# A hybrid diffusion step with a mixture of experts: four down pieces of the next expert staged ahead and copied in by GpSimd, result stores issued by ScalarE

## The chip, the core and the metric

The kernel runs on one core of one Trainium2 chip. The metric is the device time of one launch in microseconds (us), and the time of a kernel is the median of its runs. The kernel works in float32 throughout.

## The reference

One layer of a diffusion backbone for 128 context tokens and 512 latent tokens of width 1024. Two token mixers (a diagonal state-space model and a gated linear recurrence) run side by side, are merged by gates and projected. Then comes the part that the change touches, a mixture of 16 experts, in which each token goes to the best two experts of its best group:

```python
scores = jax.nn.sigmoid(x.astype(f32) @ router_w.astype(f32))
...
_, local = lax.top_k(in_group, TOP_K)
expert = best[:, None] * EXPERTS_PER_GROUP + local
wts = jnp.take_along_axis(scores, expert, axis=1)
wts = wts / jnp.sum(wts, axis=-1, keepdims=True)
...
def expert_block(args):
    xe, e = args
    return (jax.nn.silu(xe @ w_gate[e]) * (xe @ w_up[e])) @ w_down[e]
...
y_slot = yb[dest] * wts.reshape(-1)[order][:, None].astype(x.dtype)
return jax.ops.segment_sum(y_slot, tok, num_segments=n_tok)
```

The weighted sum is gated and added to the residual, and a last RMSNorm gives the output rows.

## The kernel before

The first half of the span computes the mixers and the router; the change leaves it alone. The router gives every token two places in a table of rows sorted by expert (`x_sorted`, in DRAM). Each expert's rows are padded to blocks of 64. Here 16 experts make 28 blocks. Expert 0 comes first, the others follow with the smallest, the largest, the second smallest, the second largest and so on, so small and large ones alternate. The order is computed on the device, and each engine reads what it needs of it from `router_ints` into registers: the number of blocks, the number less two (`LAST2`), and for the n-th expert its number and the index b of the last block of the expert before it.

**A block on TensorE** (L2044 to L2080) has eight gate/up passes and eight down steps. Pass f multiplies the block by a 128-column piece of gate and of up (64 matmuls of 64 columns). ScalarE takes Silu of the gate part from PSUM (L880), VectorE multiplies it by the up part into `act_t` (L1527). The two PSUM buffers of a pass alternate, so pass f waits for product f - 2 (`prod_ready`). Down step f multiplies `act_t` by down piece f in four matmuls of 512 columns. After down step 4 TensorE turns the next block's x, which ScalarE copies out of PSUM (L867).

**Weights.** One expert is 24 pieces of 512 KB in 24 slots: gate, up and down for each f. SyncE fills them (L493, L495 and L500) in one queue: for each next expert first the 16 gate/up pieces, each pair when pass f of block b is done (`gu_done`), then the 8 down pieces, each when down step f of block b is done (`down_done`). There is one set of slots, so nothing of an expert can be fetched before the last block of the expert ahead of it.

**Results.** VectorE copies the block's result from PSUM to `y_block` (L1531). GpSimd waits for that and stores it in two halves to `y_sorted` (L603). The loop runs over 35 possible blocks, the stored ones being those below `LAST2`; the rounds above do nothing. The last two blocks (26 and 27) are not stored: VectorE scales them into `y_last` and TensorE adds them to their tokens by a matmul at the end (L2096).

**The way back.** When all stores have landed, GpSimd gathers the two rows of each token from `y_sorted`, for five chunks c of 128 tokens, two indirect transfers each (L616), into three pairs of buffers `gathered`. A pair is used again when VectorE says `got_used`. VectorE adds them by `add_gathered` in 20 parts, four per chunk (two scalings, two additions). Six parts stand behind the products of block 26, ahead of its `y_last` products; eight stand one each behind the products of block 27; six more follow, ahead of the `y_last` products of block 27.

**ScalarE's loop** per block: eight Silu, the copy of x, the load of the block after next (L883). A table load stands ahead of the first Silu of each round.

## Time and profile before

| | us |
|---|---|
| median of 3 runs | 1486.16 |
| lowest and highest run | 1480.58, 1499.79 |
| profiled execution | 1485.09 |
| its span | 1483.2 |
| TensorE busy | 1366.2 (92%) |
| VectorE busy | 456.2 (31%) |
| ScalarE busy | 270.5 (18%) |
| GpSimd busy | 117.1 (8%) |

The span is the time from the first to the last instruction of the profiled execution; busy time is the sum of an engine's instructions. The mixture-of-experts blocks begin at 779 us and end at 1457 us, so they are almost half of the span. Behind them come the last sums, the last norm and the output, 26 us. An engine's idle time says what released it: `<-DMA` is a transfer that landed, `<-issue` that the profile shows nothing it waited for. Line numbers (L493) are those of the kernel before. The granted clock is 1.00 where TensorE runs at 2.4 GHz and 0.50 where it runs at 1.2.

### The profile page before, as it was taken

How to read it: one execution, taken by the hardware profiler on the slowest of the kernel's cores; microseconds unless marked ns; L12 is line 12 of the kernel's file. 1: busy time of each engine (PE TensorE's matmuls, PEld its weight loads, DVE VectorE, ACT ScalarE, POOL GpSimd, SP SyncE). 2: the span in 40 equal slices, each digit the busy share in tenths (PEclk: the TensorE clock that was granted, in tenths of full speed). 3: DMA queues.
4: the chain of work that ended last, by engine and by line, in shares of the span. 5: the costliest groups of instructions: out<-in, count | busy, mean ns of one | idle time of the engine just before them, and what ended most of it. 6: DMA issues, size and time to landing. Idle time of an engine off the chain costs nothing.

```text
span 1483.2 us, 47643 instructions
## 1 busy us (share of the span) xinstructions
PE 1366.2 (92%) x20952; PEld 1018.4 (69%) x20953; DVE 456.2 (31%) x1072; ACT 270.5 (18%) x509; POOL 117.1 (8%) x191
## 2 busy tenths in 40 slices
PE   5999999978999999999829999999999999999995
PEld 3698778756786666754617787767768686868682
DVE  4793850483623211114370011101101010101056
ACT  3305012252133000001201111111111111111112
POOL 0052412100000000000020000000000000000020
PEclk9899999999999999999858999999999999999998
DMA  7369713335420211401399916925949999999894
GB/s 303 140 169 369 131 53 86 85 129 207 143 88 29 86 57 43 198 17 69 121 367 335 383 27 256 401 93 187 394 155 354 374 367 354 378 349 388 340 388 172
DMA packets 87852, 318.33 MB, mean 215 GB/s; under 512 B 11473, under 2 KB 11857, under 8 KB 87537
## 3 DMA queue, kind: packets, MB, share of 16 engines
q1 hardware_dynamic: 72144, 268.50, 47.7%
q0 software_dynamic: 13104, 41.00, 9.4%
q10 hardware_dynamic: 2544, 7.95, 2.0%
q8 instruction: 47, 0.77, 0.2%
q14 instruction: 13, 0.10, 0.0%
HBM read 282.25 MB, written 33.06 MB: 213 GB/s over the span
## 4 chain that ended last, share of the span: by engine, by line
PE 74%; DMA 10%; DVE 6%; SPq 5%; issue 3%; ACT 2%; DVEq 0%; ACTq 0%
PE ps L2080 20%; PE ps L1609 11%; PE ps L2067 10%; PE ps L1597 9%; DMA expert_w<-in_w_down 9%; PE ps L1979 5%; PE ps L2015 5%; SPq L500 5%; PE ps L1701 2%; PE ps L1784 2%; PE ps L2044 1%; PE ps L1964 1%; DMA weight_ring<-in_stream 1%; PE ps L1624 1%; PE ps L1670 1%
## 5 line engine op out<-in xcount | busy, mean ns | idle before, releaser
L2080 PEld LDWEIGHTS ps<-x_block_t,expert_w 128*64 128x64 f32 x14336 | 429.7, 139 | 41.7 <-issue 36.0
L2080 PE MATMUL ps<-x_block_t,expert_w 128*64 128x64 f32 x14336 | 434.4, 224 | 20.3 <-DMA expert_w<-in_w_up 8.5
L2067 PE MATMUL ps<-expert_w,act_t 128*64 128x512 f32 x896 | 210.7, 599 | 5.7 <-DMA expert_w<-in_w_down 5.4
L1609 PE MATMUL ps<-h_t,weight_ring 128*128 128x320 f32 x640 | 179.0, 436 | 0.2 <-DMA weight_ring<-in_stream 0.2
L1609 PEld LDWEIGHTS ps<-h_t,weight_ring 128*128 128x128 f32 x640 | 121.6, 192 | 54.3 <-issue 7.7
L1527 DVE TENSOR_TENSOR act_t<-silu_tmp,ps 128x64 f32<-128x64 f32 x208 | 45.9, 221 | 364.5 <-ACT silu_tmp L880 364.5
L1597 PE MATMUL ps<-h_t,weight_ring 128*128 128x320 f32 x512 | 145.4, 447 | 2.7 <-ACT h_t L661 2.7
L2067 PEld LDWEIGHTS ps<-expert_w,act_t 128*64 128x64 f32 x896 | 58.2, 137 | 112.3 <-issue 108.6
L1597 PEld LDWEIGHTS ps<-h_t,weight_ring 128*128 128x128 f32 x512 | 100.1, 197 | 45.2 <-issue 7.1
L880 ACT ACTIVATE silu_tmp<-ps 128x64 f32<-128x64 f32 x224 | 50.0, 223 | 418.4 <-PE ps L2080 418.4
L1531 DVE COPY y_block<-ps 128x512 f32<-128x512 f32 x26 | 18.0, 691 | 199.5 <-PE ps L2067 199.5
L603 POOL DMA_DIRECT2D y_sorted<-y_block x52 | 27.5, 529 | 610.6 <-DVE y_block L1531 608.2
L2015 PE MATMUL ps<-w_out_sb,merged 128*128 128x512 f32 x160 | 69.3, 593 | 1.7 <-DVE merged L1343 1.7
L2015 PEld LDWEIGHTS ps<-w_out_sb,merged 128*128 128x128 f32 x160 | 30.2, 190 | 39.0 <-issue 39.0
L867 ACT ACTIVATE x_block_t<-ps 128x512 f32<-128x512 f32 x29 | 17.3, 597 | 180.3 <-PE ps L2044 180.3
L1624 PE MATMUL ps<-weight_ring,c_silu 128*32 128x128 f32 x768 | 27.7, 293 | 18.9 <-DMA weight_ring<-in_stream 14.3
L635 ACT ACTIVATE gates<-ps 128x640 f32<-128x640 f32 x16 | 11.2, 703 | 169.3 <-PE ps L1609 169.3
L880 ACT ACT_TABLE_LOAD x28 | 35.9, 1283 | 13.7 <-issue 13.7
L1624 PEld LDWEIGHTS ps<-weight_ring,c_silu 128*32 128x32 f32 x768 | 21.5, 116 | 24.1 <-issue 20.0
L590 POOL DMA_INDIRECT x_sorted<-h,router_ints x10 | 10.3, 1033 | 336.4 <-DVE router_ints L1450 333.7
L1701 PEld LDWEIGHTS ps<-weight_ring,h_t 128*128 128x128 f32 x320 | 35.9, 192 | 0.2
L1979 PE MATMUL ps<-y_hg,weight_ring 128*128 128x320 f32 x128 | 35.9, 434 | 0.0
(337 smaller groups left out, 1198.3 us busy)
## 6 DMA issues: line engine op xcount, KB each, us to landing
expert_w<-in_w_gate SPq DMA_DIRECT2D x128, 512.0 KB, 10.4
expert_w<-in_w_up SPq DMA_DIRECT2D x128, 512.0 KB, 11.8
expert_w<-in_w_down SPq DMA_DIRECT2D x128, 512.0 KB, 15.2
weight_ring<-in_stream SPq DMA_DIRECT2D x98, 512.0 KB, 5.0
x_sorted<-zero POOLq DMA_DIRECT2D x18, 512.0 KB, 14.2
x_block<-x_sorted ACTq DMA_DIRECT2D x30, 256.0 KB, 5.5
y_sorted<-y_block POOLq DMA_DIRECT2D x52, 128.0 KB, 5.5
y_sorted<-zero POOLq DMA_DIRECT2D x10, 512.0 KB, 26.1
```

The lines of the kernel that those rows point to most:

```text
L500: sp.dma_start(w_slot[3 * f + 2][:, :, :], w_down[bass.ds(e, 1), f, :, :, :] .rearrange("a p k c -> p (a k) c")).then_inc(dn_in[f], 16)
L880: nc.scalar.activation(silu[:, f % 2, :], ps[:, f % 2, 0:MB], ACT.Silu).then_inc(silu_ready, 1)
L1527: vec.tensor_tensor(act_t[:, f, :], silu[:, f % 2, :], ps[:, 2 + f % 2, 0:MB], ALU.mult)\
L1597: last = mm(pair(job)[:, a, :], w[:, k, :], h_t[:, k, a * HALF:(a + 1) * HALF], start=(k == 0), stop=(k == KD - 1))
L1609: last = mm(pair(job)[:, a, :], w[:, k, :], h_t[:, k, a * HALF:(a + 1) * HALF], start=(k == 0), stop=(k == KD - 1))
L1624: last = mm(pair_flat(job)[rows, 0, j * P:(j + 1) * P], csil[:, k, :], w[:, k, :], start=(k < 4), stop=(k >= 4))
L1701: last = mm(pair_flat(job)[:, 0, m * P:(m + 1) * P], h_t[:, k, c * P:(c + 1) * P], ring[:, slots[m], k, :], start=(k == 0), stop=(k == KD ...
L1784: last = mm(pair(job)[:, g2, i * NB + lo:i * NB + hi], lhs, rhs, start=False, stop=(i == 3 and ri == 1 and lo > 0), skip_group_check=True)
L1979: last = mm(bank(job)[:, 0:HALF], br[:, 4 * w + k, :], y[:, k, a * HALF:(a + 1) * HALF], start=(k == 0), stop=(k == 3))
L2015: last = mm(bank(job), merged[:, k, c * P:(c + 1) * P], wo[:, k, 512 * half:512 * half + 512], start=(k == 0), stop=(k == KD - 1))
L2067: last = mm(ps[MB * half:MB * half + MB, 4, :], act_t[:, f, :], w_slot[3 * f + 2][:, 4 * half:4 * half + 4, :].rearrange("p k c -> p (k c) ...
L2080: last = mm(ps[cols, 2 * w + f % 2, 0:MB], w_slot[3 * f + w][:, k, cols], x_blk_t[:, k, :], start=(k == 0), stop=(k == KD - 1))
```

## The change

Four buffers of 128x1024 (`staged`, the third lying in `small_params`) take down pieces 4 to 7 of the next expert. SyncE sends these four first, each when the staged piece of the expert before has been copied into its slot (`slot_filled`), and then the 16 gate/up pieces and down pieces 0 to 3 as before. GpSimd copies staged piece s into the slot of down piece 4 + s when it has landed and down step 4 + s of block b is done. TensorE's down steps 4 to 7 wait for the copy and not for the transfer. The two stores of a block's result go from GpSimd to ScalarE, which issues them behind the load of the block after next; its loop ends with the stored blocks, and blocks 26 and 27 are written out behind it. The gathers use two pairs of buffers in place of three.

```diff
+STAGED = 4
...
-        got += [sm[:, b_at:b_at + D], at("gathered5", ring0 + 12288, [P, D])[:, :]]
+        stage = [at("staged0", end, [P, D])[:, :], at("staged1", end + 4096, [P, D])[:, :], sm[:, b_at:b_at + D],
+                 at("staged3", ring0 + 12288, [P, D])[:, :]]
+        assert end + 8192 <= top[0] and len(stage) == STAGED
...
+            sp.wait_ge(zeroed, ZEROED)
+            sp.wait_ge(y_zeroed, 32)
+            sp.wait_ge(pick_turned, 1)
             with sp.Fori(1, EXPERTS) as n:
                 b = sp.value_load(rint[0:1, bass.ds(n + START, 1)], min_val=0, max_val=NBLK)
                 e = sp.value_load(rint[0:1, bass.ds(n + EXPERT, 1)], min_val=0, max_val=EXPERTS - 1)
+                for s in range(STAGED):
+                    sp.wait_ge(slot_filled, n * STAGED + (s + 1 - STAGED))
+                    sp.dma_start(stage[s], w_down[bass.ds(e, 1), KF - STAGED + s, :, :, :]
+                                 .rearrange("a p k c -> p (a k c)")).then_inc(stage_in[s], 16)
+                sp.wait_ge(gu_done, b * KF + 1)
+                sp.sem_inc(gate_free, 1)
                 for f in range(KF):
 
-                    sp.wait_ge(gu_done, b * KF + (f + 1))
+                    if f > 0:
+                        sp.wait_ge(gu_done, b * KF + (f + 1))
                     sp.dma_start(w_slot[3 * f][:, :, :], w_gate[bass.ds(e, 1), f, :, :, :]
                                  .rearrange("a p k c -> p (a k) c")).then_inc(gu_in[f], 16)
                     sp.dma_start(w_slot[3 * f + 1][:, :, :], w_up[bass.ds(e, 1), f, :, :, :]
                                  .rearrange("a p k c -> p (a k) c")).then_inc(gu_in[f], 16)
-                for f in range(KF):
+                for f in range(KF - STAGED):
 
                     sp.wait_ge(down_done, b * KF + (f + 1))
...
+            for s in range(STAGED):
+                pool.wait_ge(dn_in[KF - STAGED + s], 16)
+                pool.sem_inc(slot_filled, 1)
+            with pool.Fori(1, EXPERTS) as n:
+                b = pool.value_load(rint[0:1, bass.ds(n + START, 1)], min_val=0, max_val=NBLK)
+                for s in range(STAGED):
+                    f = KF - STAGED + s
+                    pool.wait_ge(stage_in[s], n * 16)
+                    pool.sem_inc(stage_full, 1)
+                    pool.wait_ge(down_done, b * KF + (f + 1))
+                    pool.sem_inc(slot_free, 1)
+                    nc.gpsimd.tensor_copy(w_slot[3 * f + 2][:, :, :].rearrange("p k c -> p (k c)"), stage[s])\
+                        .then_inc(slot_filled, 1)
             stored = pool.value_load(rint[0:1, LAST2:LAST2 + 1], min_val=EXPERTS - 2, max_val=NBLK - 2)
-            with pool.Fori(0, NBLK) as i:
-                with pool.If(i < stored):
-
-                    pool.wait_ge(y_stored, i * 32 + 32)
-                    pool.sem_inc(y_free, 1)
-                    pool.wait_ge(y_copied, i + 2)
-                    for half in range(2):
-                        pool.dma_start(y_sorted[bass.ds(i * MB, MB), 512 * half:512 * half + 512],
-                                       y_blk[MB * half:MB * half + MB, :]).then_inc(y_stored, 16)
-                pool.nop()
             pool.wait_ge(y_stored, stored * 32 + 32)
             pool.sem_inc(blocks_done, 1)
             pool.wait_ge(blocks_done, 1)
 
             for c in range(CH):
-                if c == 2:
-                    pool.wait_ge(pick_turned, 1)
-                if c >= 3:
-                    pool.wait_ge(got_used, c - 2)
+                if c >= 2:
+                    pool.wait_ge(got_used, c - 1)
                 for j in range(2):
-                    pool.indirect_dma_start(out=got[2 * (c % 3) + j], out_offset=None, in_=y_sorted,
+                    pool.indirect_dma_start(out=got[2 * (c % 2) + j], out_offset=None, in_=y_sorted,
                                             in_offset=bass.IndirectOffsetOnAxis(ap=dest(c, j), axis=0))\
...
+            last2 = act.value_load(rint[0:1, LAST2:LAST2 + 1], min_val=EXPERTS - 2, max_val=NBLK - 2)
...
+            act.wait_ge(y_zeroed, 32)
+            act.sem_inc(y_stored, 32)
...
-                with act.If(i < blocks):
+                with act.If(i < last2):
                     for f in range(KF):
                         act.wait_ge(gu_done, i * KF + f + 1)
                         nc.scalar.activation(silu[:, f % 2, :], ps[:, f % 2, 0:MB], ACT.Silu).then_inc(silu_ready, 1)
                     act.wait_ge(xt_done, i + 2)
                     copy_x()
                     act.dma_start(x_blk[0:MB, :], x_sorted[bass.ds(i * MB + 2 * MB, MB), :]).then_inc(x_blk_in, 16)
+                    act.wait_ge(y_copied, i + 2)
+                    for half in range(2):
+                        act.dma_start(y_sorted[bass.ds(i * MB, MB), 512 * half:512 * half + 512],
+                                      y_blk[MB * half:MB * half + MB, :]).then_inc(y_stored, 16)
                 act.nop()
-            act.wait_ge(x_blk_in, blocks * 16 + 32)
+            for u in range(2):
+                for f in range(KF):
+                    act.wait_ge(gu_done, last2 * KF + (u * KF + f + 1))
+                    nc.scalar.activation(silu[:, f % 2, :], ps[:, f % 2, 0:MB], ACT.Silu).then_inc(silu_ready, 1)
+                act.wait_ge(xt_done, last2 + (u + 2))
+                copy_x()
+                act.dma_start(x_blk[0:MB, :], x_sorted[bass.ds(last2 * MB + (u + 2) * MB, MB), :]).then_inc(x_blk_in, 16)
+            act.wait_ge(x_blk_in, last2 * 16 + 64)
...
-                row = got[2 * (c % 3) + j]
+                row = got[2 * (c % 2) + j]
...
-                    dve.wait_ge(y_free, i + 1)
+                    dve.wait_ge(y_stored, i * 32 + 32)
...
-                        pe.wait_ge(dn_in[f], e * 16 + 16)
+                        if f < KF - STAGED:
+                            pe.wait_ge(dn_in[f], e * 16 + 16)
+                        else:
+                            pe.wait_ge(slot_filled, e * STAGED + (f + 1 - (KF - STAGED)))
```

ScalarE, around the end of one round and the beginning of the next (the last two rows are the head of the loop). Before:

```order
L880 ACTIVATE silu_tmp<-ps 128x64 [waits gu_done]
L881 REGISTER_ALU
L867 ACTIVATE x_block_t<-ps 128x512 [waits xt_done]
L883 ISA
L883 DMA x_block<-x_sorted 64x1024
L877 UNCONDITIONAL_BRANCH
L876 REGISTER_ALU
L876 COMPARE_AND_BRANCH
...
L880 ACT_TABLE_LOAD
L880 ACTIVATE silu_tmp<-ps 128x64 [waits gu_done]
```

Now:

```order
L886 ACTIVATE x_block_t<-ps 128x512 [waits xt_done]
L904 ISA
L904 DMA x_block<-x_sorted 64x1024
L907 ISA [waits y_copied]
L907 DMA y_sorted<-y_block 64x512
L907 ISA
L907 DMA y_sorted<-y_block 64x512
L898 UNCONDITIONAL_BRANCH
L897 REGISTER_ALU
L897 COMPARE_AND_BRANCH
...
L901 ACT_TABLE_LOAD
L901 ACTIVATE silu_tmp<-ps 128x64 [waits gu_done]
```

The wait for `y_copied` and the two stores now stand between the load of x and the next round's table load and first Silu.

GpSimd, from the end of its loop to the gathers. Before, the loop holds the stores:

```order
L601 REGISTER_ALU [waits y_stored]
L603 ISA [waits y_copied]
L603 DMA y_sorted<-y_block 64x512
...
L596 REGISTER_ALU
L596 COMPARE_AND_BRANCH
L606 ISA
L616 DMA gathered_174<-y_sorted,router_ints 128x1024 [waits y_stored,blocks_done]
```

Now it holds the copies, each with a wait for its down step:

```order
L622 ISA [waits stage_in0]
L624 COPY expert_w_158<-staged_178 128x1024 [waits down_done]
...
L622 REGISTER_ALU [waits stage_in3]
L624 COPY expert_w_167<-staged_180 128x1024 [waits down_done]
L616 REGISTER_ALU
L616 COMPARE_AND_BRANCH
L626 TENSOR_LOAD router_ints
L626 ISA x2
L627 ISA
L635 DMA gathered_174<-y_sorted,router_ints 128x1024 [waits y_stored,blocks_done]
...
L635 DMA gathered_174<-y_sorted,router_ints 128x1024 [waits got_used]
```

The first gather follows the last copy of the last expert, and from the third chunk on (the gather that waits for `got_used`) a pair of buffers has to come free.

## Rows read from the trace of the kernel before

**Rows 1.** Page, busy time by engine: us (share of the span) x instructions.
```profile
PE 1366.2 (92%) x20952; PEld 1018.4 (69%) x20953; DVE 456.2 (31%) x1072; ACT 270.5 (18%) x509; POOL 117.1 (8%) x191
```

**Rows 2.** Stretches: from:to, length, busy us (x instructions) by engine, granted clock, DMA share, GB/s.
```profile
830.79:854.85 24.06, 23.23 (x554) 17.38 (x551) 2.85 (x10) 3.66 (x10) 1.05 (x2) 1.00 0.91 343
877.50:900.09 22.59, 22.59 (x555) 17.71 (x553) 2.45 (x9) 3.66 (x10) 1.05 (x2) 1.00 0.10 23
945.27:972.80 27.53, 24.57 (x555) 17.65 (x551) 2.83 (x10) 3.66 (x10) 1.05 (x2) 1.00 0.96 364
1331.69:1404.74 73.05, 69.80 (x1657) 53.17 (x1657) 7.38 (x28) 10.99 (x30) 3.16 (x6) 1.00 0.95 366
1404.74:1431.63 26.89, 24.40 (x552) 19.39 (x554) 8.73 (x15) 3.66 (x10) 8.50 (x9) 0.94 0.92 345
```

**Rows 3.** Timeline of TensorE: start us, us, engine, line, operation, [idle before <-releaser].
```profile
915.02 4.46 PE L2067 MATMUL ps<-expert_w,act_t 128*64 128x512 f32 x20
...
958.44 2.08 PE L2080 MATMUL ps<-x_block_t,expert_w 128*64 128x64 f32 x64 [0.47 <-DMA expert_w<-in_w_up]
...
961.00 2.08 PE L2080 MATMUL ps<-x_block_t,expert_w 128*64 128x64 f32 x64 [0.47 <-DMA expert_w<-in_w_up]
...
966.13 1.08 PE L2067 MATMUL ps<-expert_w,act_t 128*64 128x512 f32 x4 [0.20 <-DMA expert_w<-in_w_down]
...
1397.81 1.08 PE L2067 MATMUL ps<-expert_w,act_t 128*64 128x512 f32 x4 [0.20 <-DMA expert_w<-in_w_down]
```

**Rows 4.** Timeline of SyncE's queue, weight loads being issued.
```profile
902.30 0.35 SPq L493 DMA_DIRECT2D expert_w<-in_w_gate  x1
...
943.08 1.04 SPq L495 DMA_DIRECT2D expert_w<-in_w_up  x1
```

**Rows 5.** GpSimd's instructions grouped by line and shape: busy us, mean ns.
```profile
L547 POOL MEMSET zero<- 128x512 f32 x1 | 0.5, 544 | 0.0
...
L536 POOL CAST masks<-masks_f 128x160 uint8<-128x160 f32 x1 | 0.3, 317 | 55.1 <-DMA masks_f<-in_masks 55.1
```

**Rows 6.** Timeline of VectorE around the start of block 5.
```profile
900.39 0.69 DVE L1531 COPY y_block<-ps 128x512 f32<-128x512 f32 x1 [7.27 <-PE ps L2067]
902.42 0.22 DVE L1527 TENSOR_TENSOR act_t<-silu_tmp,ps 128x64 f32<-128x64 f32 x1 [1.34 <-ACT silu_tmp L880]
```

**Rows 7.** Timeline of ScalarE around the start of block 5.
```profile
897.72 0.48 ACTq L883 DMA_DIRECT2D x_block<-x_sorted  x1
898.66 1.28 ACT L880 ACT_TABLE_LOAD   x1 [0.49 <-issue]
902.17 0.22 ACT L880 ACTIVATE silu_tmp<-ps 128x64 f32<-128x64 f32 x1 [2.23 <-PE ps L2080]
```

**Rows 8.** Timelines of VectorE and TensorE in block 26.
```profile
1410.90 0.35 DVE L1538 TENSOR_TENSOR act_t<-silu_tmp,ps 128x64 f32<-128x64 f32 x2 [5.86 <-issue]
...
1411.18 12.96 PE L2080 MATMUL ps<-x_block_t,expert_w 128*64 128x64 f32 x384 [2.49 <-DVE act_t L1538]
```

**Rows 9.** Timeline of ScalarE behind its loop over the blocks.
```profile
1457.82 1.28 ACT L886 ACT_TABLE_LOAD   x1 [3.33 <-issue]
1459.11 0.20 ACT L886 ACTIVATE row_rms<-constants 128x1 f32<-128x1 f32 x1
```

**Rows 10.** Timeline of GpSimd in block 26, the first and sixth gather.
```profile
1411.34 1.00 POOL L616 DMA_INDIRECT gathered<-y_sorted,router_ints  x1 [4.52 <-POOLq L607]
...
1417.64 0.94 POOL L616 DMA_INDIRECT gathered<-y_sorted,router_ints  x1 [0.30 <-issue]
```

**Rows 11.** Instructions on the gathered rows: us from issue to landing.
```profile
DMA to landing us min/median/max: 7.0/8.8/11.3
```

**Rows 12.** DMA issues by line: what, engine, count, median us to landing.
```profile
x_sorted<-h,router_ints POOLq DMA_INDIRECT x10, 4.8
```

**Rows 13.** Timeline of VectorE in blocks 26 and 27.
```profile
1424.58 2.47 DVE L1506 SCALAR_TENSOR_TENSOR gathered<-gathered,router_tiles,gate_row 128x1024 f32<-128x1024 f32 x2
...
1435.16 0.22 DVE L1538 TENSOR_TENSOR act_t<-silu_tmp,ps 128x64 f32<-128x64 f32 x1 [0.23 <-DVE y_last L1519]
...
1457.05 2.81 DVE L1519 TENSOR_TENSOR y_last<-ps,gate_row 64x512 f32<-64x512 f32 x4 [0.81 <-PE ps L2067]
```

More of the change, by code:

```diff
@@ L279, in hybrid_step @@
         dn_in = [sem(f"dn_in{s}") for s in range(KF)]
+        stage_in = [sem(f"stage_in{s}") for s in range(STAGED)]
+        stage_full = sem("stage_full")
+        slot_free = sem("slot_free")
+        slot_filled = sem("slot_filled")
+        gate_free = sem("gate_free")
         route_ready = sem("route_ready")
@@ L393, in hybrid_step @@
         IN_MERGE = 12
+        Y_ZERO = (EXPERTS - 2) * MB
+        ZEROED = 16 * ((X_ROWS + P - 1) // P + (Y_ROWS - Y_ZERO + P - 1) // P - 2)
         H2_JOBS = "T0 T1 L0 T2 L1 T3 L2 T4 L3 L4".split()
@@ L554, in _ @@
                 pool.dma_start(y_sorted[r:r + n, :].rearrange("r (h d) -> r h d", h=2), bc(zero[0:n, :], 1, 2))\
-                    .then_inc(zeroed if r < Y_ROWS - 2 * P else y_stored, 16)
+                    .then_inc(zeroed if r < Y_ROWS - 2 * P else y_zeroed, 16)
             pool.wait_ge(zeroed, ZEROED)
-            pool.wait_ge(y_stored, 32)
+            pool.wait_ge(y_zeroed, 32)
             pool.wait_ge(kc_ready, 1)
@@ L863, in _ @@
             act.wait_ge(route_ready, 1)
-            blocks = act.value_load(rint[0:1, TOTAL:TOTAL + 1], min_val=EXPERTS, max_val=NBLK)
+            last2 = act.value_load(rint[0:1, LAST2:LAST2 + 1], min_val=EXPERTS - 2, max_val=NBLK - 2)
             def copy_x():
```

4 lines of the change are left out of this document (1 added, 3 removed).

## The prediction, made before the changed kernel ran

> **What bounds the kernel now.** I read the page first: TensorE is busy for 92% of the span [rows 1], so only its gaps and whatever prolongs them can move the time. Then I read the table of stretches over the mixture-of-experts stage. A block that nothing holds up takes 22.59 us (gate/up 14.93, down and the turning of the next x block 7.66), at a granted clock of 1.00 [rows 2]. The stage runs 28 blocks, numbered here 0 to 27; large and small experts alternate. Blocks 7, 12, 16, 19, 22 and 25, each the first block of a large expert behind a one-block expert, take about 27.5 us instead. The six triples that end in them (5 to 7, 10 to 12, 14 to 16, 17 to 19, 20 to 22, 23 to 25) last 72.8 us on average, the last of them 73.05, against 3 x 22.59 = 67.8 [rows 2].
>
> The timeline of TensorE tells why. In block 7 its gate/up passes start 2.56 us apart (958.44, 961.00) instead of 1.87, each on the arrival of a pair of weight pieces, so a piece of 512 KB costs 1.28 us. Then down piece 3 starts on its arrival at 966.13, and pieces 4, 5 and 7 come late too; the block ends at 972.80 [rows 2, 3]. The transfer engines work at a share of 0.96 there [rows 2]. The reason is in SyncE's queue: from 902.30 on [rows 4] it sends two whole experts, 48 pieces, one behind the other, since the small expert holds the slots for one block only.
>
> **The change, part by part.** (a) *Staging.* What leaves the burst? Follow the order of SyncE's queue from 902.30: 16 gate/up pieces and 4 down pieces of the small expert; now 4 staged pieces of the next, large expert (their buffers come free when Pool has copied the small expert's pieces, in block 5); then its 16 gate/up and its down pieces 0 to 3. The small expert's last four pieces were fetched in an idle stretch, but the large expert's last four now stand ahead of its gate/up. The last gate/up piece is thus number 40 of the burst as before, and down piece 3 number 44 as before. The waits up to 966.13 stay; what goes is what stands behind. From there to the end of the block took 6.67 us, and 6.93 in the last of the six (1397.81 to 1404.74) [rows 2, 3]; the six sum to 40.3. Without waits it is 5.0: down piece 3 of an undisturbed block starts at about 915.02 + 3 x 0.88 = 917.7, and that block ends at 900.09 + 22.59 = 922.68 [rows 2, 3]. Gain: 40.3 - 6 x 5.0 = **-10.1 us**. Block 2 loses its excess of 24.06 - 22.59 = 1.47 us as well [rows 2].
>
> Pool (GpSimd) makes 60 copies of 128x1024. The trace has none; 1024 elements cost 1.1 us by the memset (0.544 for 512) and 2.0 by the cast (0.317 for 160) [rows 5]. I take 1.5, between the two, as a copy both reads and writes but the cast's time holds a fixed part. They lie under TensorE's work, the slots being wanted a block later. SyncE waits for them ahead of the next expert's gate/up, but it then still has queued pieces for many us. Only a copy of some 4 us would let the engines run dry.
>
> (b) *Stores from ScalarE.* This part speaks against the change. Once per block ScalarE now waits for VectorE's copy of the result (block 5: 900.39 + 0.69 = 901.08 [rows 6]), issues two stores, goes round its loop, loads its table and only then does the first Silu. Before, the load ran at 898.66, ahead of the block, and the first Silu started at 902.17 [rows 7]. An issue on its queue takes 0.48, and from an issue's start to the table load are 0.94 us [rows 7]. So: 901.08, some 0.15 for the wait (the SyncE row at 902.30 stands 0.13 behind the Silu that waits for the same pass [rows 4, 7]), 0.53 for the first store with its register step, 0.94, 1.28 for the table: Silu at 903.98, product 0.25 later [rows 6, 7], TensorE's third pass 0.28 behind that, as in block 26 (1410.90 to 1411.18) [rows 8]. That is 904.5, where it is due at 900.09 + 3.73 = 903.8. I take **+0.7 us per block**. Low end 0, if the lag is hidden; high end +1.8, if each issue costs what SyncE pays on a full queue (1.04 instead of 0.48) [rows 4]. ScalarE's own issues stayed at 0.48 among SyncE's, so the low side is nearer. In the triples the delay vanishes: TensorE would need 67.8 + 3 x 0.7 = 69.9, the transfers 72.8 - 1.7 = 71.1. It counts in blocks 3, 4, 8, 9 and 13: **+3.5**. Blocks 1 and 2: 1.4 - 1.47 = **-0.1**.
>
> The table load is 1.28 us in this trace and the next instruction starts 0.01 us behind its end (1457.82 + 1.28, then 1459.11) [rows 9]. The Trainium skill ("ScalarE: Activation LUTs", What ACT_TABLE_LOAD costs) adds about 1.38 us of drain to every switch, 2.66 in all. By that the estimate would be +2.1 per block and the sum about +43 us instead of the one below; the row shows no such time, since the drain, if there is one, lies ahead of the load.
>
> (c) *Block 26.* ScalarE's loop now ends with the stored blocks, so it makes its 9 empty rounds ahead of block 26. Seven such rounds took 3.33 us, 0.47 each [rows 9]. From its start T: 0.3 + 0.69 + 0.15 + 0.53 + 0.94 to the table load as in (b), 4.2 for the rounds, 1.28 for the load, 0.53 to the third pass: T + 8.6. Before, VectorE's own empty rounds let it start at T + 6.4 (1411.18 less 1404.74) [rows 2, 8]. **+2.2 us**; the clock falls there already.
>
> (d) *The tail, the largest term.* Pool did the gathers from 1411.34 [rows 10], inside block 26. Now they stand behind the copies of the last expert, and these wait for the down passes of block 26, up to its end. Let t count from the start of block 27 (1431.63 before) [rows 2]. Last copy done at 1.5; about 1.0 for loop end and register load (no row; between the 0.3 between two gathers and all of 4.5 idle before the first, nearer the first, as no empty rounds are left) [rows 10]. Gathers at 2.5 and 3.8, since six took 6.3 + 1 us [rows 10]. They landed in 7.0 to 11.3 us under full transfer load [rows 11]; the scatters of the same size before the stage took 4.8 [rows 12]. For the first pair I take 7.0, as the last weights are still landing: data at 10.8. VectorE does six parts and four y_last products before the first product of block 27; from 1424.58 to 1435.16 that was 10.6 us [rows 13]. So the first product is at 21.4 and the third pass at 21.7, where 3.7 was due. Gate/up from there took 12.96 us in block 26 after a stop, partly at the lower clock [rows 8]: done at 34.6; down at 42.3. With two buffer pairs instead of three, the last gather waits for part 11 of VectorE, which stands behind the sixth product (31.4): part done at 32.8, second gather issued at 34.2, landed at 39.0 with 4.8, four parts (5.0) until 44.0. Then the last y_last products, which started at 1457.05, t = 25.4 [rows 13]. **+18.6 us**; low end +15.3 (4.8 throughout, copy 1.1, no restart), high end +30 (11.3 throughout). Behind it nothing changes.
>
> **Sum:** -10.1 + 3.5 - 0.1 + 2.2 + 18.6 = +14.1 us on the profiled execution's 1485.1, 1499.2; that execution lies 1.1 under the median of 1486.2, so I say **1500 us**.
>
> **Rivals.** *R1, ScalarE on the path:* its store issues or its table load cost more than their rows say, and every block starts late. With +1.8 per block: blocks 3, 4, 8, 9, 13 +9.0, blocks 1 and 2 +2.1, the triples become bound by TensorE at 67.8 + 5.4 = 73.2, +0.4 each, so +2.4 and no gain; block 26 +3.3; tail +18.6: +35.4, 1521 us. It decides above 1.1 us per block, where 67.8 + 3d passes 71.1. For it: the first Silu of a block could start only 1.1 us later today (903.8 - 0.53 - 902.17), less than one table load lasts [rows 7]. Against: short and steady issues [rows 7]. By the drain of the Trainium skill it would be some 1529.
>
> *R2, not slower:* the burst really shrinks by four pieces ahead of the gate/up, 5.1 us at 1.28, and the lag of ScalarE is hidden. Then each triple falls to 67.8: -30; block 2 -1.5; block 26 +1.5; tail +18.6: -11.4, 1475 us. It decides if in block 7 the waits from 953 to 961 go. For it: four of the 48 pieces do leave the burst. Against: the order of the queue, told above.
>
> *R3, a mild tail:* the gathers land in 4.8 and nothing else of (b): 15.3 + 1.5 - 10.1 - 1.5 = +5.2, 1491 us. *R4, a hard tail:* 11.3 us per gather, 30 - 10.1 + 3.5 - 0.1 + 2.2 = +25.5, 1512 us.
>
> **How the numbers follow.** Chances: forecast 0.50 (1495 to 1506), R1 0.15, R2 0.07, R3 0.13, R4 0.15. The range 1486 to 1519 leaves out R2 and about half of R1. A change of 2%, 29.7 us, is about what a measurement of this kernel can tell from none, so faster means under 1456 and slower over 1516. Faster needs more than R2 gives: 0.02. Slower is most of R1 and the end of R4: 0.14. The rest, 0.84, is within 2%; the forecast itself is about 1% slower.
>
> **What would show it.** Blocks 7, 12, 16, 19, 22, 25: passes still 2.56 us apart on arrivals, no wait from down piece 4 on, no issue gap behind. Block 3 or 8: a wait of about 0.7 us for act_t ahead of the third pass, with the table load inside the block. Block 27: a gap of some 18 us ahead of the third pass, waiting for act_t, the first gather behind the last copy, the granted clock at half afterwards. I am wrong if gathers start inside block 26, if the down copies hold a pass of TensorE, or if the stretch from 1457.05 on grows.

## The result, and the profile after

The changed kernel takes **1502.54 us** (median of 19 runs, 1495.88 to 1507.85), where the kernel before takes 1489.20 (19 runs, 1480.58 to 1500.49). The ratio is 1.0085, with a 95% interval of 1.0069 to 1.0102. It is slower, by 13 us and well under 2%; the prediction said 1500, 14.1 over the kernel before, whose median of three runs stood at 1486.16 then. The profiled execution took 1502.08 us, its span is 1500.3.

TensorE, VectorE and ScalarE do what they did [rows 1]; GpSimd has the copies. From the page (busy us by engine; then a group with its count, busy us, mean ns and idle time ahead):

```profile
PE 1364.2 (91%) x20952; PEld 1024.4 (68%) x20953; DVE 454.1 (30%) x1072; ACT 266.4 (18%) x508; POOL 151.7 (10%) x200
...
L624 POOL COPY expert_w<-staged 128x1024 f32<-128x1024 f32 x45 | 46.8, 1041 | 604.5 <-PE ps L2102 604.5
```

**The stage, stretch by stretch.** From the starts of the blocks on TensorE's timeline, in us:

| stretch | before | after | measured | predicted |
|---|---|---|---|---|
| blocks 1 and 2 | 46.65 | 47.11 | +0.5 | -0.1 |
| blocks 3, 4, 8, 9, 13 | 113.1 | 117.5 | +4.4 | +3.5 |
| six triples | 436.8 | 428.9 | -7.9 | -10.1 |
| block 26 | 26.89 | 28.77 | +1.9 | +2.2 |
| start of block 27 to its y_last products | 25.42 | 44.62 | +19.2 | +18.6 |
| from there to the end | 26.15 | 20.76 | -5.4 | 0 |

These sum to +12.7, in line with the medians. The two spans differ by 17.1. The other 4.4 us lie ahead of the second block: 3.4 ahead of the stage, where both kernels do the same, and 1.0 in block 0. The profiled executions of this document vary there by more than that: the stage begins at 776 to 784 us in the four kernels without staging and at 782 to 787 in the six with it. So I don't ascribe it to the change, though a few us ahead of the stage aren't excluded.

The table of stretches of the changed kernel has the columns of [rows 2]. Its rows are an undisturbed block, the first triple, the last triple, block 26, block 27, and the end:

```profile
883.25:906.75 23.50, 22.80 (x554) 17.79 (x552) 2.37 (x9) 3.56 (x10) 0.00 (x0) 1.00 0.09 22
906.75:978.67 71.92, 69.09 (x1658) 53.44 (x1656) 7.11 (x27) 10.68 (x30) 8.09 (x8) 1.00 0.98 372
1334.51:1406.15 71.64, 69.08 (x1658) 53.44 (x1656) 7.11 (x27) 10.67 (x30) 8.09 (x8) 1.00 0.98 373
1406.15:1434.92 28.77, 24.36 (x555) 19.34 (x552) 2.37 (x9) 3.56 (x10) 2.41 (x3) 0.94 0.80 294
1434.92:1479.54 44.62, 24.51 (x556) 19.14 (x554) 28.45 (x33) 3.87 (x11) 13.27 (x12) 0.81 0.55 182
1479.54:1500.30 20.76, 10.77 (x40) 4.01 (x36) 15.47 (x19) 7.11 (x15) 0.00 (x0) 0.75 0.31 126
```

The undisturbed block is 0.91 longer than its counterpart of 22.59 in [rows 2]; the transfer engines are at 0.09 in it, so transfers aren't the reason. In block 27 TensorE works for 24.51 us of 44.62.

**A block's start on ScalarE**, to be held against [rows 7] (block 5 starts at 906.75 here). Then VectorE and TensorE in the same block:

```profile
904.39 0.52 ACTq L904 DMA_DIRECT2D x_block<-x_sorted  x1
907.92 1.15 ACTq L907 DMA_DIRECT2D y_sorted<-y_block  x2
909.53 1.28 ACT L901 ACT_TABLE_LOAD   x1 [4.70 <-issue]
910.82 0.34 ACT L901 ACTIVATE silu_tmp<-ps 128x64 f32<-128x64 f32 x2
```

```profile
907.07 0.69 DVE L1563 COPY y_block<-ps 128x512 f32<-128x512 f32 x1 [7.28 <-PE ps L2102]
911.08 0.35 DVE L1559 TENSOR_TENSOR act_t<-silu_tmp,ps 128x64 f32<-128x64 f32 x2 [3.32 <-ACT silu_tmp L901]
```

```profile
906.75 3.90 PE L2115 MATMUL ps<-x_block_t,expert_w 128*64 128x64 f32 x128
911.36 11.42 PE L2115 MATMUL ps<-x_block_t,expert_w 128*64 128x64 f32 x384 [0.70 <-DVE act_t L1559]
```

The result's copy ends at 907.76. Behind it on ScalarE stand both stores, the round of the loop, the table load, and only then the first Silu, so two passes are done before one product is. The third pass starts 4.61 us into the block; 3.73 is where it was due.

**The end of the triple.** TensorE, blocks 6 and 7:

```profile
953.77 3.90 PE L2115 MATMUL ps<-x_block_t,expert_w 128*64 128x64 f32 x128
958.37 9.56 PE L2115 MATMUL ps<-x_block_t,expert_w 128*64 128x64 f32 x320 [0.70 <-DVE act_t L1559]
968.40 2.08 PE L2115 MATMUL ps<-x_block_t,expert_w 128*64 128x64 f32 x64 [0.47 <-DMA expert_w<-in_w_up]
970.31 3.02 PE L2102 MATMUL ps<-expert_w,act_t 128*64 128x512 f32 x12
973.54 1.94 PE L2102 MATMUL ps<-expert_w,act_t 128*64 128x512 f32 x8 [0.20 <-DMA expert_w<-in_w_down]
```

Against [rows 3]: the waits for the last gate/up piece and for down piece 3 are still there, and the two starts are 5.14 us apart, as they were (961.00 to 966.13). Behind down piece 3 nothing waits. Ahead of the last pass the waits are gone too, though: each block of the triple takes 0.91 us longer, and the pieces come in time. Over the six triples the wait for down piece 3 stands in all, the one for the last gate/up piece in three.

**The tail.** GpSimd, then VectorE, then TensorE, around block 27, which starts at 1434.92:

```profile
1435.52 1.04 POOL L624 COPY expert_w<-staged 128x1024 f32<-128x1024 f32 x1
1436.89 1.00 POOL L635 DMA_INDIRECT gathered<-y_sorted,router_ints  x1 [0.33 <-issue]
...
1468.81 1.17 POOL L635 DMA_INDIRECT gathered<-y_sorted,router_ints  x1 [0.30 <-issue]
```

```profile
1445.83 2.48 DVE L1538 SCALAR_TENSOR_TENSOR gathered<-gathered,router_tiles,gate_row 128x1024 f32<-128x1024 f32 x2 [17.87 <-DMA gathered<-y_sorted,router_ints]
...
1456.41 0.22 DVE L1570 TENSOR_TENSOR act_t<-silu_tmp,ps 128x64 f32<-128x64 f32 x1 [0.23 <-DVE y_last L1551]
...
1474.40 2.48 DVE L1538 SCALAR_TENSOR_TENSOR gathered<-gathered,router_tiles,gate_row 128x1024 f32<-128x1024 f32 x2 [0.84 <-DMA gathered<-y_sorted,router_ints]
```

```profile
1456.68 12.63 PE L2115 MATMUL ps<-x_block_t,expert_w 128*64 128x64 f32 x384 [17.86 <-DVE act_t L1570]
...
1479.22 5.40 PE L2131 MATMUL ps<-y_last,last_tokens_t 64*128 64x512 f32 x16 [2.25 <-issue]
```

The first gather starts right behind the last copy, at 1436.89, where the kernel before had it in block 26 [rows 10]. VectorE waits 17.87 us for it, and TensorE 17.86 for the products queued behind VectorE's six parts. In the first 2 us behind that gap the granted clock is 0.50, in the next 2 it is 0.82 and then 1.00; the six passes take 12.63 us, where 11.42 are enough at 1.00 (block 5). The last row is the surprise: TensorE's last stage follows its down steps after 2.25 us. Before, that was 4.40:

```profile
1455.93 1.08 PE L2067 MATMUL ps<-expert_w,act_t 128*64 128x512 f32 x4 [0.16 <-DMA expert_w<-in_w_down]
1461.42 6.06 PE L2096 MATMUL ps<-y_last,last_tokens_t 64*128 64x512 f32 x16 [4.40 <-issue]
```

### The profile page after: what moved, and what is told of

Same layout as the page of the kernel before. It is cut to its first block, busy times and chain, and to the rows that moved or that the text cites. A ratio compares the mean times of both kernels' runs of the same rounds, so it can differ in the third digit from the quotient of the medians.

```text
span 1500.3 us, 47865 instructions
## 1 busy us (share of the span) xinstructions
PE 1364.2 (91%) x20952; PEld 1024.4 (68%) x20953; DVE 454.1 (30%) x1072; ACT 266.4 (18%) x508; POOL 151.7 (10%) x200
## 4 chain that ended last, share of the span: by engine, by line
PE 73%; DMA 9%; DVE 6%; issue 5%; ACT 2%; ACTq 2%; SPq 1%; POOL 1%; DVEq 0%; POOLq 0%
PE ps L2115 17%; PE ps L2102 12%; PE ps L1641 11%; PE ps L1629 9%; DMA expert_w<-in_w_down 7%; PE ps L2011 5%; PE ps L2047 5%; PE ps L1733 2%; PE ps L1816 2%; ACTq L907 2%; PE ps L2076 1%; DVE y_block L1563 1%; DMA weight_ring<-in_stream 1%; PE ps L1656 1%; SPq L520 1%
## 5 line engine op out<-in xcount | busy, mean ns | idle before, releaser
L2115 PEld LDWEIGHTS ps<-x_block_t,expert_w 128*64 128x64 f32 x14336 | 432.0, 140 | 65.1 <-DVE act_t L1570 22.6
L2102 PE MATMUL ps<-expert_w,act_t 128*64 128x512 f32 x896 | 205.7, 596 | 1.4 <-DMA expert_w<-in_w_down 1.2
L624 POOL COPY expert_w<-staged 128x1024 f32<-128x1024 f32 x45 | 46.8, 1041 | 604.5 <-PE ps L2102 604.5
L901 ACT ACTIVATE silu_tmp<-ps 128x64 f32<-128x64 f32 x208 | 43.7, 223 | 285.6 <-PE ps L2115 285.3
L901 ACT ACT_TABLE_LOAD x26 | 33.4, 1283 | 117.7 <-issue 117.7
L608 POOL DMA_INDIRECT x_sorted<-h,router_ints x10 | 10.3, 1030 | 337.6 <-DVE router_ints L1482 334.9
L1656 PEld LDWEIGHTS ps<-weight_ring,c_silu 128*32 128x32 f32 x768 | 21.5, 116 | 24.2 <-issue 17.3
```

Of the source, the lines that this page charges most:

```text
L624: nc.gpsimd.tensor_copy(w_slot[3 * f + 2][:, :, :].rearrange("p k c -> p (k c)"), stage[s])\
L901: nc.scalar.activation(silu[:, f % 2, :], ps[:, f % 2, 0:MB], ACT.Silu).then_inc(silu_ready, 1)
L1656: last = mm(pair_flat(job)[rows, 0, j * P:(j + 1) * P], csil[:, k, :], w[:, k, :], start=(k < 4), stop=(k >= 4))
L2102: last = mm(ps[MB * half:MB * half + MB, 4, :], act_t[:, f, :], w_slot[3 * f + 2][:, 4 * half:4 * half + 4, :].rearrange("p k c -> p (k c) ...
L2115: last = mm(ps[cols, 2 * w + f % 2, 0:MB], w_slot[3 * f + w][:, k, cols], x_blk_t[:, k, :], start=(k == 0), stop=(k == KD - 1))
```

## The experiments

Ratios are to the kernel before, run on the same chip in the same session, with 95% intervals. The changed kernel stands at 1.0085 on that scale; the kernel before stood at 1488.4 in the session of experiments 1 to 4 and at 1489.2 in that of 5 to 8, so kernels of different sessions are compared by their ratios. Triples are the mean of the six; "tail" is block 27 from its start to its last y_last products, "end" what follows.

| | us | ratio | one block | triples | block 26 | tail | end |
|---|---|---|---|---|---|---|---|
| before | 1489.2 | 1 | 22.6 | 72.8 | 26.9 | 25.4 | 26.2 |
| changed | 1502.5 | 1.0085 | 23.5 | 71.5 | 28.8 | 44.6 | 20.8 |
| stores_only | 1492.1 | 1.0024 | 23.5 | 73.0 | 28.1 | 24.8 | 24.7 |
| gathers_ahead | 1487.8 | 0.9986 | 23.5 | 71.4 | 29.3 | 28.5 | 19.4 |
| table_load_out | 1492.3 | 1.0024 | 22.6 | 70.9 | 26.1 | 46.2 | 19.5 |
| large_down_ahead_of_staged | 1496.2 | 1.0057 | 23.5 | 70.6 | 29.6 | 44.9 | 20.6 |
| both_repairs | 1480.3 | 0.9944 | 22.6 | 71.2 | 26.1 | 33.3 | 21.3 |
| both_and_order | 1468.4 | 0.9873 | 22.6 | 69.1 | 25.4 | 33.4 | 21.6 |
| two_pairs | 1487.0 | 1.0001 | 22.6 | 73.0 | 25.4 | 32.1 | 23.2 |
| no_empty_rounds | 1483.0 | 0.9970 | 22.6 | 72.7 | 25.4 | 29.5 | 19.5 |

**1. The stores alone (stores_only).** The kernel before, with the stores on ScalarE, and neither staging nor copies. Against the changed kernel this takes out, among others:

```diff
-                    sp.wait_ge(slot_filled, n * STAGED + (s + 1 - STAGED))
...
-            with pool.Fori(1, EXPERTS) as n:
...
-                    nc.gpsimd.tensor_copy(w_slot[3 * f + 2][:, :, :].rearrange("p k c -> p (k c)"), stage[s])\
-                        .then_inc(slot_filled, 1)
...
-                row = got[2 * (c % 2) + j]
+                row = got[2 * (c % 3) + j]
```

> The kernel before with one part of the change: the result stores issued by ScalarE, nothing staged, three pairs of gather buffers. Theory (the tail is made by the copies that stand ahead of the gathers, the stores cost about 0.9 us per block that nothing else hides): blocks 3, 4, 8, 9, 13 at 23.5 us, the six triples unchanged at 72.8 since their transfers set the end, block 26 about +1.9, first gather still inside block 26 and block 27 at about 25.4. Sum 5 x 0.9 + 1 + 1.9 = +7 us, ratio to before about 1.005. Rival (the stores move the tail, for instance because the last store lands late): gathers behind block 26 and the ratio near 1.017. Rival (ScalarE's lag is nothing without the copies): ratio 1.000.

Measured: 1492.12 us, 1.0024 (1.0004 to 1.0043). TensorE in block 5 of this kernel:

```profile
907.42 3.90 PE L2082 MATMUL ps<-x_block_t,expert_w 128*64 128x64 f32 x128
912.02 11.42 PE L2082 MATMUL ps<-x_block_t,expert_w 128*64 128x64 f32 x384 [0.70 <-DVE act_t L1529]
```

The same 0.70 without one copy on GpSimd: the lag belongs to the stores. It shows in three of the five single blocks in full (23.51) and hardly in the other two (22.79, 22.85). Those two follow a triple whose last down pieces came late; there TensorE starts the block after an idle moment (0.54 us for block 8), which the staging takes away. The triples stay at 73.0: bound by transfers, they absorb the lag, as step (b) said. The first gather is in block 26 again, at 1418.96, and the tail is 24.8. So the stores cost 3.9 us in this trace, where I expected 7 (3.0 single blocks, 0.5 blocks 1 and 2, 1.3 triples, 1.2 block 26, less 2.1 behind), and the other nine of the change's 12.7 come with the staging and what was moved for it. Staging without the move of the stores wasn't run.

**2. Gathers ahead (gathers_ahead).** The changed kernel; the gathers of chunks 0 and 1 stand ahead of the last expert's four copies:

```diff
-            with pool.Fori(1, EXPERTS) as n:
-                b = pool.value_load(rint[0:1, bass.ds(n + START, 1)], min_val=0, max_val=NBLK)
+            def fill(n, b):
...
+            with pool.Fori(1, EXPERTS - 1) as n:
+                fill(n, pool.value_load(rint[0:1, bass.ds(n + START, 1)], min_val=0, max_val=NBLK))
...
+                if c == 2:
+                    fill(EXPERTS - 1, pool.value_load(rint[0:1, EXPERTS - 1 + START:EXPERTS + START], min_val=0,
+                                                      max_val=NBLK))
```

> The changed kernel with one edit on GpSimd: the first four gathers (chunks 0 and 1) are issued ahead of the copies of the last expert. Theory (the tail of +19 us is the wait of these gathers for the copies): the gap of 17.9 us ahead of the third pass of block 27 goes, some 2 to 4 us of VectorE's waits stay because only two pairs of buffers are left, and the stretch behind the last y_last products stays at 20.8, or grows as TensorE's empty rounds come back. About -16 us against the changed kernel, ratio to before about 0.998. Rival (two pairs of buffers are what makes the tail late): the gap moves into block 27 and most of the 19 us stay, ratio 1.008.

Measured: 1487.82 us, 0.9986 (0.9962 to 1.0009). The tail falls from 44.6 to 28.5. TensorE in block 27:

```profile
1438.25 3.90 PE L2120 MATMUL ps<-x_block_t,expert_w 128*64 128x64 f32 x128
1443.38 5.82 PE L2120 MATMUL ps<-x_block_t,expert_w 128*64 128x64 f32 x192 [1.23 <-DVE act_t L1575]
1451.04 5.82 PE L2120 MATMUL ps<-x_block_t,expert_w 128*64 128x64 f32 x192 [1.84 <-DVE act_t L1575]
```

A wait of 17.86 us has become 1.23 and 1.84. That shows the order of GpSimd's queue as the main cause of the change's loss: 16.1 of the 19.2 us in the tail. What the two pairs of buffers have in the other 3 no run of the change shows. With that one term undone the kernel can't be told from the one before.

**3. The table load out of the loop (table_load_out).** The changed kernel; ScalarE's block 0 is written out ahead of its loop, and the loop then has no table load at its head:

```diff
+            block_of(0, slice(2 * MB, 3 * MB), slice(0, MB))
+            with act.Fori(1, NBLK) as i:
+                with act.If(i < last2):
+                    block_of(i, bass.ds(i * MB + 2 * MB, MB), bass.ds(i * MB, MB))
```

> The changed kernel with ScalarE's first block written out ahead of its loop, so that no table load stands in the loop; waits and stores are where they were. Theory (the lag per block is two stores and a table load of 1.28 us behind the wait for y_block; without the load the path has time to spare): blocks 3, 4, 8, 9, 13 back to 22.6 us, blocks 1 and 2 together 45.2 to 46, triples 71.1 as the transfers still set their end, block 26 about -1.3. About -9 us, ratio to before about 1.0025. Rival (the wait and the two stores alone are too long): blocks stay at 23.0 or more, ratio 1.006 or above.

Measured: 1492.26 us, 1.0024 (0.9995 to 1.0053). ScalarE and TensorE in block 5 (start 903.88):

```profile
905.04 1.16 ACTq L907 DMA_DIRECT2D y_sorted<-y_block  x2
906.68 0.22 ACT L900 ACTIVATE silu_tmp<-ps 128x64 f32<-128x64 f32 x1 [4.72 <-PE ps L2115]
```

```profile
903.88 15.10 PE L2115 MATMUL ps<-x_block_t,expert_w 128*64 128x64 f32 x512
...
959.61 2.08 PE L2115 MATMUL ps<-x_block_t,expert_w 128*64 128x64 f32 x64 [0.59 <-DVE act_t L1559]
962.16 2.08 PE L2115 MATMUL ps<-x_block_t,expert_w 128*64 128x64 f32 x64 [0.47 <-DMA expert_w<-in_w_up]
964.73 2.08 PE L2115 MATMUL ps<-x_block_t,expert_w 128*64 128x64 f32 x64 [0.47 <-DMA expert_w<-in_w_up]
```

The stores are still where they were, 1.16 us after the block's start, and yet the eight passes run through without a gap: with the table load gone the lag is gone, in every block (22.59). By the ratios that is 9 us less than the change, as expected; by the traces 12: 4.6 in single blocks, 1.9 in blocks 1 and 2, 3.2 in the triples, 2.7 in block 26 and 1.3 at the end, less 1.6 in the tail. And the passes of block 7 are 2.56 us apart again, on the arrival of pieces, as in [rows 3]: what step (a) forecast for the change, and what the change itself doesn't show because the lag covers it.

**4. Another order of SyncE's queue (large_down_ahead_of_staged).** The changed kernel; where the next expert is a large one, its gate/up and down pieces 0 to 3 are sent first and the staged four behind them:

```diff
+                if staged_first:
+                    staged()
...
+                if not staged_first:
+                    staged()
+
+            with sp.Fori(0, EXPERTS // 2 - 1) as h:
+                expert(h * 2 + 1, True)
+                expert(h * 2 + 2, False)
+            expert(EXPERTS - 1, True)
```

> The changed kernel with one edit in SyncE's queue: for the large experts (every second one) the 16 gate/up pieces and down pieces 0 to 3 are sent first and the four staged pieces last; for the small ones the staged pieces still come first. Theory (the triples end when down piece 3, number 44 of the burst, lands; staging took nothing from ahead of it): gate/up becomes number 36, down piece 3 number 40, no wait for a transfer is left in blocks 7 to 25 and the triples fall from 71.5 to the 70.5 of three blocks at 23.5, so -6 us, ratio to before 1.0045. Rival (the order does not matter, the transfers' rate does): the waits only move to down steps 4 to 7 and the triples stay at 71.5, ratio 1.0085.

Measured: 1496.18 us, 1.0057 (1.0033 to 1.0081). TensorE, block 7:

```profile
957.15 11.42 PE L2125 MATMUL ps<-x_block_t,expert_w 128*64 128x64 f32 x384 [0.70 <-DVE act_t L1569]
968.40 4.46 PE L2112 MATMUL ps<-expert_w,act_t 128*64 128x512 f32 x20
```

No wait for a transfer is left, and the triples take 70.5 to 70.8 us, three blocks of 23.5. That shows two things at once: the order of the queue, and not the volume of the burst, set the waits of the triples; and the triples of the change, at 71.5, were within 1 us of TensorE's own limit with the lag in it.

**5. Both repairs (both_repairs)** joins the edits of 2 and 3 and has no other:

> The changed kernel with both edits: the first four gathers ahead of the last expert's copies, and the table load out of ScalarE's loop. Theory (the two costs are independent): the gains add up, ratio to before 0.9986 - 0.0061 = 0.9925, 1477 us; triples at 70.9 us, undisturbed blocks at 22.6, last y_last products of block 27 at about 28.5 us from its start. Rival (once the tail is short, another wait takes it back, for instance the gathers compete with the last weights): ratio 0.996 or more.

Measured: 1480.30 us, 0.9944 (0.9919 to 0.9968). Faster than the kernel before. The time doesn't decide between the two expectations, as 0.9925 and 0.996 both lie in the interval; the trace shows another wait, as the rival said. Blocks and triples are as in 3 (71.2 and 70.9); but the tail is 33.3, not 28.5. Of these 4.7 us, 2.7 are VectorE's wait for the gather of chunk 2, 6.07 us against 3.40 in experiment 2. The other 2.1 are TensorE's clock behind that wait:

```profile
1444.03 7.94 PE L2120 MATMUL ps<-x_block_t,expert_w 128*64 128x64 f32 x192 [4.51 <-DVE act_t L1575]
```

The granted clock of the first 4 us of this row is 0.50, and the row takes 7.94 us; in experiment 2 the same 192 matmuls follow a wait of 1.84 us at a clock of 1.00 and take 5.82. GpSimd issues the gather at the same place, 3.9 us into the block, in both; it lands later here. The recorded rival, that the gathers compete with the last weights, fits: the blocks are shorter and the transfers are not, so the transfer engines stay at a share of 1.0 until 15 us into block 27 (13 in experiment 2, where the share is at 0.9 from 10 us on), and a down piece of the last expert lands 15.4 us after its issue, against 12.2 (medians of four). No run tests it.

**6. All three (both_and_order)** adds the order of 4 to that:

> The same with SyncE's order for the large experts, the four staged pieces behind gate/up and down pieces 0 to 3. Theory (the triples are now held by the number of pieces ahead of down piece 3, and three undisturbed blocks take 67.8 us): the triples fall from 70.9 to 67.8 to 68.5, 6 x 2.7 = -16 us, ratio to before 0.9815, 1461 us. Rival (the staged pieces, now numbers 41 to 44 of the burst and copied only after that, arrive too late for down steps 4 to 7): the triples end at about 70, ratio 0.990, with TensorE waiting for a copy.

Measured: 1468.36 us, 0.9873 (0.9834 to 0.9912): **the fastest of the study**, 1.3% ahead of the kernel before and some 2% ahead of the change. The triples take 68.6 to 69.7, between the 67.8 to 68.5 that I expected and the 70 of the rival; against 67.8 without any wait that is 8.1 us for the six. Waits of TensorE for GpSimd's copies are 1.8 of it, as the rival said (row of the waits: us in total, times, longest), five gaps of some 0.5 us ahead of a block are another 2.5, the rest I haven't assigned:

```profile
PE ps L2117 <- POOL expert_w L633: 1.8, 6, 0.7
```

It falls short of the expected 1461 by the triples (12.5 us gained, not 16) and by the tail, again. VectorE, then TensorE, in block 27, where the granted clock behind the wait is 0.50 for 4 us as in experiment 5:

```profile
1425.51 1.28 DVE L1553 SCALAR_TENSOR_TENSOR gathered<-gathered,router_tiles,gate_row 128x1024 f32<-128x1024 f32 x1 [6.14 <-DMA gathered<-y_sorted,router_ints]
```

```profile
1426.98 8.38 PE L2130 MATMUL ps<-x_block_t,expert_w 128*64 128x64 f32 x192 [4.58 <-DVE act_t L1585]
```

**7. Two pairs of gather buffers (two_pairs).** The kernel before with that one part of the change:

```diff
-                if c >= 3:
-                    pool.wait_ge(got_used, c - 2)
+                if c >= 2:
+                    pool.wait_ge(got_used, c - 1)
...
-                row = got[2 * (c % 3) + j]
+                row = got[2 * (c % 2) + j]
```

> The kernel before with one part of the change: two pairs of gather buffers instead of three. Theory (the pairs matter little as long as the gathers start in block 26): gathers of chunks 2 to 4 wait for VectorE, the last y_last products start some 2 to 3 us later than 25.4 us into block 27, part of it hidden by TensorE's own rounds; ratio 1.000 to 1.002. Rival (the pairs are a main part of the tail): +8 us or more, ratio 1.005.

Measured: 1486.99 us, 1.0001 (0.9971 to 1.0031). The tail grows from 25.4 to 32.1, by 6.6 us where I expected 2 to 3 and the rival had 8. VectorE waits for the third, fourth (0.28 us) and fifth chunk:

```profile
1438.11 1.28 DVE L1502 SCALAR_TENSOR_TENSOR gathered<-gathered,router_tiles,gate_row 128x1024 f32<-128x1024 f32 x1 [3.70 <-DMA gathered<-y_sorted,router_ints]
...
1454.74 2.48 DVE L1502 SCALAR_TENSOR_TENSOR gathered<-gathered,router_tiles,gate_row 128x1024 f32<-128x1024 f32 x2 [5.11 <-DMA gathered<-y_sorted,router_ints]
```

The whole kernel doesn't show it. In this profile the end is 2.9 us shorter (as in the change, where the last down step is no longer the last to come: VectorE's y_last products start 1.67 us behind it) and block 26 is 1.5 shorter; what else takes back the rest of the 6.6 in the median I can't say from one profile, and the interval of 0.3% (4.4 us) would hide a part. The third pair is thus worth 6.6 us of the tail in this trace; its worth in the whole kernel isn't settled.

**8. No empty rounds on TensorE (no_empty_rounds).** The kernel before, the loop bound set to the 28 blocks of this input instead of 35, which is no valid kernel for other inputs:

```diff
-            with pe.Fori(0, NBLK) as i:
+            with pe.Fori(0, 28) as i:
```

> The kernel before with one edit that holds for this input alone: TensorE's loop over blocks makes 28 rounds, the number of blocks here, instead of 35. Theory (the stretch behind the last y_last products is 26.2 us before and 20.8 in the changed kernel because TensorE, let go by the late last down piece, still has its seven empty rounds ahead of it there, and its clock falls meanwhile): the gap of 4.40 us ahead of the last sums shrinks to about 1, the stretch falls to 21 to 23 us, ratio 0.997. Rival (the stretch is set by VectorE and ScalarE): it stays at 26 us.

Measured: 1483.00 us, 0.9970 (0.9943 to 0.9998). TensorE at the end:

```profile
1457.14 2.80 PE L2067 MATMUL ps<-expert_w,act_t 128*64 128x512 f32 x12
1459.86 1.99 PE L2096 MATMUL ps<-y_last,last_tokens_t 64*128 64x512 f32 x8
1463.09 1.99 PE L2096 MATMUL ps<-y_last,last_tokens_t 64*128 64x512 f32 x8 [1.24 <-DVE y_last L1519]
```

The gap of 4.40 us between the down steps and the last stage is 0. The matmuls behind it run at a granted clock of 1.00, eight of them in 1.99 us, where the sixteen of before took 6.06 at 0.61. The end takes 19.5 us instead of 26.2. Not all of these 6.7 us are the rounds: TensorE waited 3.03 us for an up piece in this execution, the tail is 4.1 longer, and VectorE's last y_last products start 1.7 us behind the last down step, not with it. Counted from the end of the last down step, 26.15 us have become 21.15, 5.0 less; the ratio says 4.5, and its interval ends just under 1. The end from VectorE's first sum behind that stage (L1554) on is 16.5 us in all ten kernels of the table, so nothing else has moved there. So in the kernel before, seven empty rounds of TensorE's loop lie on the path at the end.

## Why the prediction was right, and where it wasn't

**(a) Staging: the mechanism held, the gain was cut by the lag.** The order of SyncE's queue decides, as said: what stands behind down piece 3 went, the wait for down piece 3 stayed, and another order alone takes all waits for transfers away (experiment 4). Of the passes 2.56 us apart, which were to stay, the change shows next to nothing, since the lag gives the pieces time; experiment 3 shows them again. The term of -10.1 (40.3 - 6 x 5.0 is 10.3, a slip that changes nothing) was -7.9 in the change, and -11.1 in experiment 3, without the lag. The step that was mis-sized is "TensorE would need 67.8 + 3 x 0.7 = 69.9, the transfers 72.8 - 1.7 = 71.1": TensorE's own sum is 70.5, and lag and late pieces add up in part, to 71.5, instead of the larger hiding the smaller. GpSimd's copy takes 1.04, not 1.5, near the low bound, and holds nothing.

**(b) Stores: right path, 0.2 us short.** +0.91 per block instead of +0.7. From the start of the block, the stores begin at 1.17 us (1.14 by the sum), the table load at 2.78 (2.61), the Silu at 4.07 (3.89), the third pass at 4.61 (4.4). The two issues with what lies between them and the load take 1.61 where the sum had 1.47, and Silu to third pass takes 0.54. Blocks 1 and 2 came out at +0.5 instead of -0.1. The table load ended at 910.81 and the Silu started 0.01 later; the drain of the Trainium skill ("ScalarE: Activation LUTs", What ACT_TABLE_LOAD costs), by which the estimate was +2.1 per block, isn't in the measured +0.91, and taking the whole load away gave back no more than that. The page states it for a switch to a different set of tables, and the rows don't say which set a load takes up. But where this kernel goes from Ln to Exp and on to Sigmoid there is no room for it either: the activation ahead ends at 436.46, the load (L821) takes 436.48 to 437.76, the next activation starts at 437.77, and 0.02 us behind its second one stands the next load. There the measurement and the page differ. **R1** needed over 1.1 us and didn't come; it was nearer than its price suggests, since the lag did reach the triples.

**(c) Block 26:** +1.9 against +2.2. The empty rounds of ScalarE lie there, as the row shows: 8.41 us of idle time ahead of the load, where a block without them has 4.70.

```profile
1412.64 1.28 ACT L913 ACT_TABLE_LOAD   x1 [8.41 <-issue]
```

**(d) The tail: right almost row by row.** Against t = 0 at the start of block 27: the first gather at 1.97 (predicted 2.5), data used at 10.9 (10.8), first product at 21.5 (21.4), last gather issued at 33.9 (34.2), its data used at 39.5 (39.0), the last y_last products at 44.6 (44.0). The gathers landed in 4.2 to 7.6 us, around the two values taken, 4.8 and 7.0. The clock at half came too, for about 3 us. Experiment 2 shows the cause. R3 and R4 were the same mechanism at other prices.

**"Behind it nothing changes" failed**, by -5.4 us, and it is the largest miss of the sum. I had looked at VectorE's y_last products as the start of the end [rows 13], and not at what TensorE does between its last down step and its last stage: seven empty rounds of the loop. Where the down steps wait for late pieces, as before, the rounds follow them and cost 4.40 us; in the change TensorE was held by products long before, the pieces had all landed, and the gap is 2.25. That is 2.15 of the 5.4 us. The first sixteen matmuls take 5.40 instead of 6.06, another 0.66. The other 2.5 are time that the tail already counts: in the change VectorE's last y_last products start 2.6 us behind the last down step, held by the last gather, while in the kernel before they start with it (0.04), so there the whole gap lies behind their start. Experiment 8 shows the rounds as the cause; why 2.25 remains in the change, rather than 0, I didn't test. It is 2.25 to 2.27 in all six kernels with staging.

The total came out near because misses cancel: +2.2 for (a), +1.5 for (b) and blocks 1 and 2, +0.6 for the tail, -0.3 for block 26, -5.4 at the end are -1.4 in all, and the medians say -0.8. **R2** is excluded: the waits for the last gate/up piece stayed. Its idea was sound, but it needs another order of the queue and a covered lag: experiment 6.

## What to carry to other kernels

When work moves to another engine, write down that engine's whole queue at the new place, since the price is what now stands behind it: here four 1 us copies ahead of a gather, which themselves wait for the last down steps, cost 16 us, and two half-microsecond store issues cost 0.9 us in every block only because a table load stood behind them. Pieces that are sent early leave the queue at their old place only: what stood behind them there gains, and what they are now sent ahead of keeps its number. Ask for every piece which number it has before and after. A wait of TensorE can cost more than its length: behind one of 4.51 us the granted clock was 0.50 for 4 us here (experiment 5), behind one of 1.84 us it stayed at 1.00 (experiment 2). And at the end of a loop that runs over empty rounds, look at which engine does them last.

## What the runs showed of the hardware that was not expected

**GpSimd and VectorE hold each other up on SBUF.** The 45 copies in the group row of the change have a mean of 1.04 us. In experiment 2 the last four stand beside VectorE's scalings, which read two operands from SBUF. GpSimd, then VectorE:

```profile
1435.24 3.83 POOL L623 COPY expert_w<-staged 128x1024 f32<-128x1024 f32 x2 [16.46 <-PE ps L2107]
1439.01 2.04 POOL L623 COPY expert_w<-small_params 128x1024 f32<-128x1024 f32 x1
1440.99 1.03 POOL L623 COPY expert_w<-staged 128x1024 f32<-128x1024 f32 x1
```

```profile
1431.21 2.47 DVE L1543 SCALAR_TENSOR_TENSOR gathered<-gathered,router_tiles,gate_row 128x1024 f32<-128x1024 f32 x2
...
1436.34 3.80 DVE L1543 SCALAR_TENSOR_TENSOR gathered<-gathered,router_tiles,gate_row 128x1024 f32<-128x1024 f32 x2
```

The copies beside VectorE's additions and scalings take 1.85, 2.03 and 2.04, the last, beside VectorE's y_last products with an operand in PSUM, 1.03 again; the two scalings take 3.80 instead of 2.47. The ends alternate, as if only one of the two worked at a time: copy 1437.09, scaling 1438.17, copy 1439.07, scaling 1440.14, copy 1441.05. Experiments 5 and 6 have the same 3.80. This agrees with the Trainium skill ("SBUF — State Buffer", SBUF: two separate sides), where the two engines share a pair of ports as an exclusive lock, held for a whole instruction against a VectorE operation with two SBUF inputs. Here it adds 1.3 us to VectorE's queue, ahead of the products that TensorE waits for in block 27.

**Empty rounds have a price per engine.** ScalarE has 8.41 us of idle time ahead of block 26's table load with nine rounds in it, 3.7 more than in a block without them, about 0.4 a round. TensorE has 4.40 for seven, about 0.6, and 0 with the rounds taken out (experiment 8). Where an engine reaches them last, they are on the path, though nothing is computed in them.
